# The residual additions of the post-norms move from GpSimd to VectorE, one behind each scaled tile

## What was changed

`residual` leaves GpSimd's program at all six post-norms and becomes a function of VectorE's. `scaled` calls it for tile j-1 behind scaled tile j, and for the last tile at the end. ScalarE's and the stores' waits on `r_done` stay as they are.

```diff
@@ GpSimd
-            def residual(key):
-
-                k = NORM_AT[key]
-                c = cols_of(key[2])
-                for j in range(KD):
-                    pool.wait_ge(n_t, T_AT[k] + j + 1)
-                    pool.tensor_tensor(res[:, j, c], res[:, j, c], y[:, j, c], ALU.add).then_inc(r_done, 1)
...
-                residual((f"s{s}", "post", 0))
                 low(1, u[1])
-                residual((f"s{s}", "post", 1))
-                residual((f"s{s}", "post", 2))
...
                 adds((f"s{s + 1}", "post", 1))
-                residual((f"s{s + 1}", "post", 0))
                 unit_low(f"pe{layer}", 1)
                 adds((f"s{s + 1}", "post", 2))
-                residual((f"s{s + 1}", "post", 1))
                 gate = f"pg{layer}"
                 slot, use, _ = USES[gate, 0]
                 split(slot, use, (fd_rd, 24 * (f0 + NF)))
-                residual((f"s{s + 1}", "post", 2))
...
@@ VectorE
+            def residual(key, j):
+
+                c = cols_of(key[2])
+                dve.wait_ge(n_t, T_AT[NORM_AT[key]] + j + 1)
+                V.tensor_tensor(res[:, j, c], res[:, j, c], y[:, j, c], ALU.add).then_inc(r_done, 1)
+
             def scaled(key):
...
                     V.scalar_tensor_tensor(y[:, t, c], y[:, t, c], gain_col(g, j), spread_to(kind),
                                            ALU.mult, ALU.mult).then_inc(n_t, 1)
+                    if kind == "post" and j:
+                        residual(key, j - 1)
+                if kind == "post":
+                    residual(key, KD - 1)
```

More of the change, by code:

```diff
@@ L902, in _ @@
             gain("kb", 1)
-            residual(("s4", "post", 0))
             unit_low("kb", 1)
             gain("vb", 0)
-            residual(("s4", "post", 1))
-            residual(("s4", "post", 2))
             adds(("s4", "pre", 0))
@@ L929, in _ @@
             tail_pool(1)
-            for b in range(NB):
-                residual(("s7", "post", b))
         @block.tensor
```

## The program it belongs to

```python
def rms_norm(x, g):
    xf = x.astype(jnp.float32)
    y = xf * lax.rsqrt(jnp.mean(xf * xf, axis=-1, keepdims=True) + EPS)
    return (y * g.astype(jnp.float32)).astype(x.dtype)
...
            r = r + rms_norm(y, g_mix_post[i])
            h = rms_norm(r, g_ffn_pre[i])
            f = (jax.nn.silu(h @ w_gate[i]) * (h @ w_up[i])) @ w_down[i]
            r = r + rms_norm(f, g_ffn_post[i])
            e = p[i] @ w_ple[i]
            gate = jax.nn.sigmoid(rms_norm(r, g_ple_gate[i]) @ w_ple_gate[i])
            r = r + rms_norm(e * gate, g_ple_post[i])
```

## Baseline

| | |
|---|---|
| time, median of three runs | 3402.84 us |
| profiled execution | 3405.2 us, span 3403.4 us |
| TensorE busy | 3094.3 us, 91% |
| VectorE busy | 2141.0 us, 63% |
| GpSimd busy | 1168.0 us, 34% |
| ScalarE busy | 991.2 us, 29% |
| chain that ended last | PE 71%, DVE 11%, issue 6%, POOL 5%, ACT 3% |
| of it, residual additions on POOL (L818) | 1% |
| mean granted TensorE clock | 0.956 of full speed |

### One profiled run, no edit

One profiled execution on the slowest core, in us unless ns is written; L12 is line 12 of the kernel. 1 busy time (PEld: TensorE's weight loads), 2 busy tenths in 40 slices (PEclk: granted clock), 3 DMA queues, 4 the chain that ended last, 5 costly groups with the idle time before them and its releaser, 6 DMA issues.

```text
span 3403.4 us, 58488 instructions
## 1 busy us (share of the span) xinstructions
PE 3094.3 (91%) x21250; PEld 2983.6 (88%) x21250; DVE 2141.0 (63%) x3925; ACT 991.2 (29%) x2248; POOL 1168.0 (34%) x675
## 2 busy tenths in 40 slices
PE   7887999897999999997988879989699999999787
PEld 6877999896999999996877878879699999999777
DVE  5545999646556565556574579982756555565565
ACT  3222666533000000003442156662410000000242
POOL 4221000155433333345465400004633333343464
PEclk9998999998999999998998989999899999999889
DMA  2467444220111111111102465532011111111111
GB/s 105 149 253 239 115 123 124 69 92 28 44 43 49 43 43 49 43 50 44 44 19 96 135 157 121 131 75 101 25 38 44 49 43 49 43 49 37 57 37 52
DMA packets 163118, 264.68 MB, mean 78 GB/s; under 512 B 95040, under 2 KB 108880, under 8 KB 162624
## 3 DMA queue, kind: packets, MB, share of 16 engines
q1 hardware_dynamic: 163008, 263.21, 24.8%
HBM read 197.74 MB, written 65.42 MB: 77 GB/s over the span
## 4 chain that ended last, share of the span: by engine, by line
PE 71%; DVE 11%; issue 6%; POOL 5%; ACT 3%; DMA 3%; SPq 1%; DVEq 0%; ACTq 0%; POOLq 0%
PE ps L1205 28%; PE ps L938 13%; PE ps L939 12%; PE ps L940 12%; PE ps L1114 3%; DVE probs_t_lo L2058 2%; POOL pre_sums L809 2%; DVE neg_max L2044 2%; DVE sublayer_out L1877 1%; DVE pre_sums L1853 1%; PE ps L973 1%; DVE act_lo L1892 1%; POOL residual L818 1%; DMA vA_lo<-stage_lo 1%; ACT probs_t_hi L1554 1%
## 5 line engine op out<-in xcount | busy, mean ns | idle before, releaser
L782 POOL TENSOR_TENSOR weight_hi<-weight_raw,ones 128x1024 fp32r<-128x1024 f32 x194 | 384.1, 1980 | 1995.0 <-DVEq L438 741.7
L2106 DVE TENSOR_TENSOR sublayer_out<-ps,sublayer_out 128x352 f32<-128x352 f32 x1008 | 528.3, 524 | 535.0 <-PE ps L940 526.8
L1205 PE MATMUL ps<-act_hi,weight_hi 128*128 128x352 f32 x2112 | 690.4, 327 | 54.4 <-ACT ffn_act L1599 38.2
L1205 PE MATMUL ps<-act_lo,weight_hi 128*128 128x352 f32 x2112 | 685.6, 325 | 0.0
L1205 PE MATMUL ps<-act_hi,weight_lo 128*128 128x352 f32 x2112 | 684.7, 324 | 0.0
L938 PE MATMUL ps<-act_hi,weight_hi 128*128 128x352 f32 (+2 forms) x1392 | 474.1, 341 | 55.8 <-POOL weight_lo L787 32.3
L787 POOL TENSOR_TENSOR weight_lo<-weight_raw,weight_hi 128x1024 fp32r<-128x1024 f32 x201 | 498.6, 2480 | 24.5 <-ACT weight_hi L1589 9.3
L939 PE MATMUL ps<-act_lo,weight_hi 128*128 128x352 f32 (+2 forms) x1392 | 458.4, 329 | 0.0
L940 PE MATMUL ps<-act_hi,weight_lo 128*128 128x352 f32 (+2 forms) x1392 | 458.1, 329 | 0.0
L1205 PEld LDWEIGHTS ps<-act_hi,weight_hi 128*128 128x128 f32 x2112 | 400.6, 190 | 58.3 <-issue 50.0
L1205 PEld LDWEIGHTS ps<-act_lo,weight_hi 128*128 128x128 f32 x2112 | 401.6, 190 | 1.3 <-issue 0.7
(11 more groups left out here) (166 smaller groups left out, 6146.5 us busy)
## 6 DMA issues: line engine op xcount, KB each, us to landing
weight_raw<-units SPq DMA_DIRECT2D x201, 512.0 KB, 3.3
k_hi<-kB_hi SPq DMA_DIRECT2D x32, 328.0 KB
qA_hi<-stage_hi SPq DMA_DIRECT2D x16, 528.0 KB, 2.7
qA_lo<-stage_lo SPq DMA_DIRECT2D x16, 528.0 KB, 3.8
q_hi<-qA_hi SPq DMA_DIRECT2D x16, 528.0 KB
q_lo<-qA_lo SPq DMA_DIRECT2D x16, 528.0 KB
kA_hi<-stage_hi SPq DMA_DIRECT2D x8, 656.0 KB, 3.0
kA_lo<-stage_lo SPq DMA_DIRECT2D x8, 656.0 KB, 4.7
```

The costliest lines, as they stand in the source:

```text
L782: pool.tensor_tensor(wh[:, slot, :], wraw[:, slot, :], ones[:, 0:1].to_broadcast((P, UW)), ALU.mult).then_inc(w_hi[slot], 1)
L1205: mm = nc.tensor.matmul(ps[:, 3 * slot + b, 0:TB], a, x, start=(k == 0 and pas == 0), stop=(k == KD - 1 and pas == 2))
L2106: V.tensor_tensor(y[:, m, c], src, y[:, m, c], ALU.add).then_inc(f_acc, 1)
```

## Forecast, written ahead of the run

The prediction took TensorE to bound the feed-forward loops, with additions acting only where it waits for norms. Terms +5.6, +1.3, +2 and -2 gave +7 us, with rounding and overlap +5 to +8: 3408.5 us expected, between 3397 and 3419.

## On the chip

New time over old: 1.0098, so slower.

The changed kernel takes 3436.39 us, the median of four runs (3431.72 to 3441.18), against 3402.51 us before: a ratio of 1.0098, with an interval from 1.008 to 1.0115, so 27 to 39 us are lost. The profiled execution took 3431.72 us, the fastest of the four.

The account below looks back on a forecast made before the run.

Parts of the forecast that it names:

- The price of an addition: On VectorE between scaled tiles: about 0.48 us each, so a block of eight scaled tiles and eight additions takes some 7.8 us.
- a draw: Last block of a norm: VectorE's some 7.8 us equal the 7.8 us after which GpSimd ends its eight additions.
- the blocks before it cost the most: Blocks before a norm's last: VectorE's extra 3.8 us each stand ahead of its squares, gate products and next inverse.
- VectorE gets time back: VectorE's other SBUF work, no longer beside GpSimd's additions, speeds up: two low parts from 1.83 us to about 1.0.
- That credit: Time returned against 3.8 us per block: about 1 us each at layer 1's end, nearly 6.5 after layer 0's gate.
- After each attention, about +1: Stretch after each layer's attention: a net loss of about 1 us, so +2 in all.
- After layer 0's gate, +1.3: Stretch after layer 0's gate: two blocks at 3.8 us get back nearly 6.5, leaving +1.3 us.
- At the end of layer 1, +5.6: End of layer 1: two blocks cost 3.8 us each and get about 1 back, +5.6 us.
- After each feed-forward, -1: After each feed-forward: evacuations held up 5 to 6 us, gate weight splits some 7 us sooner; -1 each.
- The strongest way to the other side: Feed-forward and attention stretches: GpSimd's addition queue ends last; freeing it returns 8 us per layer, 3393 us; no separate chance.

## Review

### Why the prediction was wrong

**The cause.** The kernel lost 34 us (3402.51 to 3436.39, a ratio of 1.0098) chiefly because the residual additions of the first two frame blocks of each norm (blocks 0 and 1) stand, on VectorE, ahead of the next block's sums of squares, for which TensorE waits. With these two blocks alone on VectorE the kernel lost 27 us (1.0075); with the last block alone, 8 us (1.0025). Where the additions of the first two blocks after layer 1's gate were put behind the block's sums, 6.1 of the 7.4 us lost in that stretch came back, with the same number of additions. The move was tried in that one stretch; for the others the waits speak: TensorE's wait for block 1's sums grew from 0.70 to 3.37 us after each attention, from 2.74 to 4.62 after layer 0's gate and from 1.99 to 4.40 after layer 1's. The traces show three things in the stretches behind the two attentions and the two gates, which together grew by 26.7 us:

- **TensorE's clock, some 8.6 us.** Behind the grown waits after layer 0's attention and layer 1's gate the granted clock was 0.50 and 0.51 where it had been 1.00, and the products went at 0.29 instead of 0.16 us each. With products that nothing reads put into the waits, and all else left, the four stretches gave back 8.6 us (8.5 by the timed runs, though the intervals of the two ratios overlap).
- **GpSimd held up beside VectorE, 7.2 us by one edit.** VectorE now makes the twelve low parts behind the last scaled tile at 0.5 us each, and the first of GpSimd's sums of squares waits them out: it took 5.25 us, where those after it took 0.95. With the second operand of these low parts read from PSUM the stretches shortened by 3.2, 2.4 and 1.6 us. That this is 7.2 us of the loss isn't shown: in the kernel before, too, the two engines slowed each other there, and with the last block alone on VectorE, which brings the same late sums, the four stretches grew by 0.8 us in sum.
- **VectorE's time in line, the remainder.** It would be 11 us (26.7 less 8.6 less 7.2) if the other two were whole and did not overlap; the two edits weren't tried together, so this is a subtraction and no measurement.

**What held.** The price of an addition: 0.48 us between scaled tiles and 7.8 us for a block of eight scaled tiles and eight additions were forecast, and 7.5 us was measured for the last block of the program (3418.47 to 3425.98). That this last block is a draw: 7.5 us now, 7.8 with GpSimd. That the blocks before it cost the most, 27 us against 8. And that VectorE gets time back where GpSimd no longer works beside it: four low parts of block 0 after layer 0's attention fell from 4.12 to 2.07 us.

**The steps that failed.** The prediction charged 3.8 us of VectorE time for each of two blocks, 7.6 us in a stretch, and then let most of it come back, because VectorE's other work would no longer share its time with GpSimd's additions. That credit is the term that failed: it was to leave 2 us after the two attentions, 1.3 after layer 0's gate and 5.6 after layer 1's, 8.9 in all. The four stretches grew by 26.7 us; two blocks in four stretches, with no credit at all, make 30.4. With these two blocks alone on VectorE they grew by 21.2, so that some 9 us came back where 21.5 were counted on. VectorE's low parts did run faster, but they stand behind the sums for which TensorE waits, and what they saved VectorE spent idle, waiting for a spread that came late: after layer 0's attention, 4.20 us where it had been 0.95. The first row is of the kernel before, the second of the changed kernel:

```profile
761.31 4.02 DVE L1877 SCALAR_TENSOR_TENSOR sublayer_out<-sublayer_out,gains,ps 128x352 f32<-128x352 f32 x8 [0.95 <-PE ps L973]
...
760.21 1.07 DVE L1864 SCALAR_TENSOR_TENSOR sublayer_out<-sublayer_out,gains,ps 128x352 f32<-128x352 f32 x2 [4.20 <-PE ps L954]
```

Term by term:

- "After each attention, about +1": measured +8.0 and +5.2 us. This is half of the miss. The term had neither the clock nor GpSimd's late sums; it took the time that VectorE gets back for a plain gain.
- "After layer 0's gate, +1.3": measured +6.1. Here nearly 6.5 us were to come back. Products put into TensorE's wait gave back 2.5 us, the low parts with one SBUF input 2.4.
- "At the end of layer 1, +5.6": measured +7.4. The extra 3.8 us for each of two blocks less 1 us each was near; what lacked was the clock, 2.8 us there.
- "After each feed-forward, -1": measured +1.6 and +0.7. The last sums of squares were held up by 5.8 and 6.0 us, as forecast (5 to 6), but GpSimd began to split the gate's weights only 1.9 us sooner, where some 7 were forecast.
- The strongest way to the other side, that GpSimd's queue of additions ends last and its relief returns 8 us per layer, did not show: no stretch got shorter.

What could have been read beforehand is in the trace of the kernel before. After layer 0's feed-forward TensorE's products start every 0.29 us at a granted clock of 0.50, behind a wait of 2.06 us, while behind the wait of 1.99 us after layer 1's gate the clock stayed at 1.00; so a longer wait of TensorE should have been priced with the products behind it at either level. And the two engines were seen to slow each other: low parts of 1.0 us beside GpSimd's additions, 0.5 without. I read that as a debt that GpSimd's absence would pay back, and not as a resource that the faster engine would then hold.

The Trainium skill, "SBUF — State Buffer", section "Who interferes with whom", says that a VectorE instruction with two SBUF inputs contends with a GpSimd instruction that reads SBUF, that one with at most one SBUF input does not (outside VectorE's two-port modes), and that the order of issue decides which of the two is blocked. The traces agree on the inputs: one sum of GpSimd took 5.25 us beside low parts with two SBUF inputs and 0.95 beside low parts with one. In the other direction a residual addition took 2.17 us instead of 0.52 where a split of a weight on GpSimd had started before it.

**What stays open.** The last block alone on VectorE costs 8 us by its timed runs but 0.8 us in the four stretches of its one trace; most of what that trace has beyond the one before, 4.9 of 6.9 us, lies in parts with unchanged instructions. The split of the 26.7 us into three is not measured as a whole. And the changed kernel's own runs spread over 9.5 us (3431.72 to 3441.18), where those before spread over 3.5; two traces of experiments have a feed-forward of layer 1 that is 2.4 us longer, and its cause is open.

### What to carry to other kernels

An engine with idle time is no free home for work: ask what its next instruction releases, and put the added work behind that instruction instead of ahead of it; here, behind layer 1's gate, the move cost 7.4 us with the additions of two blocks in one place and 1.3 in the other. When a wait of TensorE grows, price the products behind it at the half clock as well. And when work leaves one of VectorE and GpSimd, ask which of the two will now run without a gap, and what the other has to do at that time.

### What the runs showed of the hardware

That VectorE can hold up GpSimd not for one instruction but for a whole train of them was not expected: one 128x352 sum took 5.25 us until twelve VectorE instructions with two SBUF inputs, of 0.5 us each or a little less, were over, and so in each of the three places with this pattern (5.25, 4.58 and 5.24 us). It isn't always so. In the kernel before, four of the same low parts and five of the same sums took turns, at 1.2 us for a pair, though the last of ScalarE's high parts was done at 786.40 us:

```profile
787.57 4.83 DVE L1892 SCALAR_TENSOR_TENSOR act_lo<-residual,gains,act_hi 128x352 fp32r<-128x352 f32 x4
...
787.25 5.94 POOL L809 TENSOR_TENSOR pre_sums<-pre_sums,pre_squares 128x352 f32<-128x352 f32 x5 [1.48 <-ACT pre_squares L1410]
```

What decides between turns and a train, no run here shows. In the other direction a VectorE addition of 0.52 us took 2.17 us beside one weight split of GpSimd (2.62 us):

```profile
1586.59 2.17 DVE L1855 TENSOR_TENSOR residual<-residual,sublayer_out 128x352 f32<-128x352 f32 x1
...
1585.76 2.62 POOL L787 TENSOR_TENSOR weight_lo<-weight_raw,weight_hi 128x1024 fp32r<-128x1024 f32 x1
```

And products that nothing reads shortened the four stretches of the changed kernel, by 8.6 us in one trace of each: they fill time in which TensorE waits, and the products behind it then go at 0.16 instead of 0.29 us each, at a granted clock of 1.00 instead of 0.50.
